# The products with ones of a channel norm inside the next step's products, and another split of the channel sum

**Trace summary.** How to read it: one execution, slowest core, us unless ns; L and a number is a source line. 1 busy time by engine, 2 the same in 40 slices (tenths; PEclk the granted TensorE clock), 3 DMA queues, 4 the chain that set the end, 5 groups by cost and what they waited for, 6 DMA issues and landing times.

```text
span 3072.5 us, 42634 instructions
## 1 busy us (share of the span) xinstructions
PE 3005.4 (98%) x16775; PEld 2575.4 (84%) x16775; DVE 1547.6 (50%) x2760; ACT 1080.4 (35%) x1978; POOL 611.1 (20%) x597
## 2 busy tenths in 40 slices
PE   8988999999999999999999999999999999999998
PEld 7767778888888888888888888888899999899976
DVE  8987754445797740003398762002379765200023
ACT  5765442234355530003255532001335543300012
POOL 4962100000482000000086000000048300100001
PEclk9999999999999999999999999999999999999999
DMA  8865678898654355556655454556565434455543
GB/s 302 276 239 179 230 251 291 289 304 299 230 192 164 132 210 188 195 194 207 220 191 191 138 190 181 192 192 217 189 204 175 158 128 177 149 173 175 178 164 118
DMA packets 173159, 620.09 MB, mean 202 GB/s; under 512 B 20528, under 2 KB 23344, under 8 KB 172448
## 3 DMA queue, kind: packets, MB, share of 16 engines
q1 hardware_dynamic: 172000, 616.96, 58.6%
q10 hardware_dynamic: 960, 0.40, 0.0%
HBM read 478.05 MB, written 139.33 MB: 201 GB/s over the span
## 4 chain that ended last, share of the span: by engine, by line
PE 84%; DVE 8%; issue 2%; DMA 2%; ACT 2%; POOL 2%; SPq 0%; ACTq 0%; POOLq 0%; DVEq 0%
PE PS L915 57%; PE PS L975 7%; PE PS L977 7%; PE PS L976 7%; DVE PS L1712 2%; PE PS L1086 2%; PE PS L1115 1%; PE PS L1071 1%; PE PS L949 1%; DVE w_lo L1934 1%; POOL y L814 1%; DMA out_y_prompt<-x 1%; PE PS L894 1%; DVE pc L1828 1%; DVE pc L1861 1%
## 5 line engine op out<-in xcount | busy, mean ns | idle before, releaser
L915 PE MATMUL PS<-h_hi,w_hi 128*128 128x512 f32 (+2 forms) x3328 | 1059.5, 351 | 10.0 <-DVE u L1996 4.0
L915 PE MATMUL PS<-h_lo,w_hi 128*128 128x512 f32 (+2 forms) x3328 | 1051.3, 349 | 0.0
L915 PE MATMUL PS<-h_hi,w_lo 128*128 128x512 f32 (+2 forms) x3328 | 1051.1, 349 | 0.0
L915 PEld LDWEIGHTS PS<-h_hi,w_hi 128*128 128x128 f32 x3328 | 588.9, 188 | 94.0 <-issue 15.0
L915 PEld LDWEIGHTS PS<-h_hi,w_lo 128*128 128x128 f32 x3328 | 588.9, 188 | 78.0
L915 PEld LDWEIGHTS PS<-h_lo,w_hi 128*128 128x128 f32 x3328 | 589.2, 188 | 77.2 <-issue 1.5
L814 POOL TENSOR_TENSOR y<-y,prod 128x512 f32<-128x512 f32 (+1 forms) x333 | 431.9, 1326 | 154.4 <-ACT prod L1399 141.2
L1712 DVE SCALAR_TENSOR_TENSOR PS<-u,dw,PS 128x512 f32<-128x512 f32 (+1 forms) x604 | 434.1, 766 | 7.0
L2144 DVE TENSOR_TENSOR f<-PS,tmp 128x512 f32<-128x512 f32 (+1 forms) x88 | 61.6, 700 | 745.2 <-PE PS L915 725.8
L1542 ACT ACTIVATE tmp<-PS 128x512 f32<-128x512 f32 (+1 forms) x88 | 53.3, 606 | 699.2 <-PE PS L915 678.8
L975 PE MATMUL PS<-w_hi,f_hi 128*128 128x512 f32 x704 | 275.4, 391 | 1.2 <-ACT ostash_d L1356 1.1
(11 more groups left out here) (247 smaller groups left out, 3631.1 us busy)
## 6 DMA issues: line engine op xcount, KB each, us to landing
w_lo<-lo_dram SPq DMA_DIRECT2D x372, 512.0 KB, 4.5
w_hi<-hi_dram SPq DMA_DIRECT2D x372, 512.0 KB, 3.6
w_raw<-in_w_stream SPq DMA_DIRECT2D x124, 512.0 KB, 4.6
hi_dram<-w_hi SPq DMA_DIRECT2D x124, 512.0 KB, 5.3
lo_dram<-w_lo SPq DMA_DIRECT2D x124, 512.0 KB, 5.1
x<-in_x_prompt SPq DMA_DIRECT2D x4, 2048.0 KB, 12.1
xs<-in_x_prompt SPq DMA_DIRECT2D x12, 512.0 KB, 5.4
out_y_prompt<-x SPq DMA_DIRECT2D x3, 2048.0 KB, 10.7
```

The costliest lines, as they stand in the source:

```text
L915: last = nc.tensor.matmul(PS[:, k0 + off, col:col + n], w, x[:, k, c0:c0 + n], start=first and k == 0, stop=stop and k == KT - 1)
```

**Old kernel.**

- time, median of 3 runs: 3078.64 us (3076.8 to 3081.72)
- profiled execution: 3074.33 us, span 3072.5 us
- TensorE busy: 3005.4 us (98%)
- VectorE busy: 1547.6 us (50%)
- ScalarE busy: 1080.4 us (35%)
- GpSimd busy: 611.1 us (20%)
- granted TensorE clock, mean: 0.997 of full speed

**Reference program.**

```python
def layernorm(x, g, b):
    xf = x.astype(jnp.float32)
    mu = jnp.mean(xf, axis=-1, keepdims=True)
    xc = xf - mu
    y = xc * lax.rsqrt(jnp.mean(xc * xc, axis=-1, keepdims=True) + EPS)
    return (y * g.astype(jnp.float32) + b.astype(jnp.float32)).astype(x.dtype)
...
def conv_branch(u_hist, w_dw, b_dw, ln_g, ln_b, w_pw):
    rhs = w_dw.reshape(CONV_WIDTH, 1, CONV_CHANNELS).astype(u_hist.dtype)
    y = lax.conv_general_dilated(u_hist, rhs, window_strides=(1,), padding='VALID',
                                 dimension_numbers=('NWC', 'WIO', 'NWC'),
                                 feature_group_count=CONV_CHANNELS) + b_dw
    y = jax.nn.silu(layernorm(y, ln_g, ln_b))
    return y @ w_pw
```

**Change tried.** Three things. In every block the products with ones no longer stand between two steps: the mean is multiplied inside the following feature-major step, ahead of its fourth of eight contraction tiles (nine products later, eighteen in the last block), and the squares likewise two steps on. VectorE adds its share of the tiles into a tile of its own, `rest_sum`, before it waits for GpSimd's part, and adds the two parts last. In the first block GpSimd sums four channel tiles (0, 1, 3, 5) and VectorE four (2, 4, 6, 7); in the others it stays six and two.

```diff
+        rest_sum = at("rest_sum", R_p, [P, YW])
...
+        def norm_beside(b):
+
+            return True
+
+        def summed_by_pool(b):
+
+            return (0, 2, 4, 1, 3, 5) if b else (0, 1, 3, 5)
...
                         for ct in (0, 2, 4):
-                            pool.wait_ge(conv_step, taps_done(b, ct))
+                            if ct in summed_by_pool(b):
+                                pool.wait_ge(conv_step, taps_done(b, ct))
                         for ct in (1, 3, 5):
                             pool.wait_ge(prod_used, adds_done(b, ct))
                         total = sq_sum[:, 0:yw]
-                        link(nc.gpsimd.tensor_tensor(total, y[:, 0, 0:yw], y[:, 2, 0:yw], ALU.add))
-                        for ct in (4, 1, 3):
+                        c0, c1, *others, last = summed_by_pool(b)
+                        link(nc.gpsimd.tensor_tensor(total, y[:, c0, 0:yw], y[:, c1, 0:yw], ALU.add))
+                        for ct in others:
                             link(nc.gpsimd.tensor_tensor(total, total, y[:, ct, 0:yw], ALU.add))
-                        nc.gpsimd.tensor_tensor(total, total, y[:, 5, 0:yw], ALU.add).then_inc(y_part, 1)
+                        nc.gpsimd.tensor_tensor(total, total, y[:, last, 0:yw], ALU.add).then_inc(y_part, 1)
...
-            def feature_major(b, s, x_hi, x_lo, parts, turn_between=None):
+            def feature_major(b, s, x_hi, x_lo, parts, turn_between=None, beside=None):
...
+                    if beside is not None and k == KT // 2 - 1:
+                        beside()
...
+                        ln = s - S_A - ln_shift(b)
                         if b or s >= 2:
-                            feature_major(b, s, h_hi, h_lo, groups(b))
+                            beside = None
+                            if norm_beside(b) and ln == 4:
+                                beside = lambda: channel_means(b, ypieces)
+                            if norm_beside(b) and ln == 6:
+                                beside = lambda: channel_squares(b, ypieces)
+                            feature_major(b, s, h_hi, h_lo, groups(b), beside=beside)
...
-                        ln = s - S_A - ln_shift(b)
-                        if ln == 3:
-                            if b:
-                                pe.wait_ge(pn_ok, post_tile(b - 1, tiles(b - 1) - 1, 1) + 1)
+                        if ln == 3 and b:
+                            pe.wait_ge(pn_ok, post_tile(b - 1, tiles(b - 1) - 1, 1) + 1)
+                        if ln == 3 and not norm_beside(b):
                             channel_means(b, ypieces)
-                        if ln == 5:
+                        if ln == 5 and not norm_beside(b):
                             channel_squares(b, ypieces)
...
             def sum_tiles(b):
 
-                total = sq_sum[:, 0:YW if ext(b) else T]
+                yw = YW if ext(b) else T
+                total, rest = sq_sum[:, 0:yw], rest_sum[:, 0:yw]
                 dve.wait_ge(conv_step, taps_before(b + 1))
+                c0, c1, *others = [ct for ct in range(KT) if ct not in summed_by_pool(b)]
+                link(TT(rest, y[:, c0, 0:yw], y[:, c1, 0:yw], ALU.add))
+                for ct in others:
+                    link(TT(rest, rest, y[:, ct, 0:yw], ALU.add))
                 dve.wait_ge(y_part, b + 1)
-                link(TT(total, total, y[:, 6, 0:YW if ext(b) else T], ALU.add))
-                TT(total, total, y[:, 7, 0:YW if ext(b) else T], ALU.add).then_inc(y_summed, 1)
+                TT(total, total, rest, ALU.add).then_inc(y_summed, 1)
```

**Forecast.** TensorE, 98% busy, was taken to bound the kernel, so only its idle time and order matter. Terms: -2.8 (block 0) + 2 x 1.8 (blocks 1, 2) + 2.0 (block 3) = +2.8 us, 3081.4 us; range 3074 to 3086.

**Outcome.** Slower: a run takes 0.66% more time than it did.

| | before | after |
|---|---|---|
| time, median | 3079.11 us (4 runs) | 3098.87 us (3095.65 to 3099.73, 4 runs) |
| ratio, 95% interval | | 1.0066 [1.0053, 1.0078] |
| span of the profiled execution | 3072.5 us | 3097.4 us |
| TensorE busy | 3005.4 us | 3016.3 us |

The change makes the kernel slower by about 20 us, 0.66%. That lies outside the predicted range. TensorE executes the same products; the longer span is idle time of TensorE (67.1 us before, 81.1 us after) and products that take longer (10.9 us more busy time).

The account below looks back on a forecast made before the run.

Parts of the forecast that it names:

- 5.6 us of new waits in the later blocks: Later blocks: TensorE loses 1.8 us in each of blocks 1 and 2, and 2.0 us in block 3.
- The sum was ready in the later blocks, so nothing is removed there: Later blocks: the channel sum was already ready, so the change removes no wait of TensorE.
- The mean comes 2.0 us later and TensorE loses 1.8 us at the transposes of probabilities in the second and the third block: Blocks 1 and 2: mean nine products (2.0 us) later; with about 0.2 us of slack TensorE loses 1.8 us in each.
- the normalising starts 2.0 us later: Later blocks: VectorE already waited 3.41 us for the mean, 0.33 us for the squares; its normalising starts about 2.0 us later.
- In the last block the wait of 2.69 us for the gate grows by 2.0 us: Block 3: TensorE's 2.69 us wait for ScalarE's gate, behind the same chain, grows by 2.0 us.
- the strongest way to a clear loss: Longer waits also restart TensorE slowly, some 1.3 us each, giving about 3086 us; slower by over 0.2% had chance 0.08.
- The first block gains up to 5.9 us, gives most of it back at the first transposes and keeps 2.8 us: Block 0: removed sum wait and slow restart gain up to 5.9 us; waiting at first probability transposes leaves about 2.8 us.
- 4 x 0.69 = 2.8 us: First block: four VectorE additions of about 0.69 us follow the last tap, putting the sum near 185.0 instead of 187.9.

**Why the prediction was wrong: the late mean also holds up ScalarE's read of a gate result.**

The main cause: in the three later blocks the change makes the products of the channel mean and of the squares nine products, 2 us each, later. TensorE then waits in new places, 12.8 us in all, and behind several of these waits it runs at half clock, four times at a cost of about 1.7 us, which is nearly all of the other 7.7 us that these blocks lose. With the products put back between the steps in the later blocks alone, and all else as changed, the kernel took 3077.03 us beside 3076.61 us for the kernel before, ratio 1.0007 [0.9998, 1.0016], where the full change has 1.0066 [1.0053, 1.0078].

The prediction was a loss of 2.8 us: 5.6 us of new waits in the later blocks, nothing for the clock, and 2.8 us won in the first block.

- "The sum was ready in the later blocks, so nothing is removed there": right. The product of the mean ran without a wait there before and after.
- "The mean comes 2.0 us later and TensorE loses 1.8 us at the transposes of probabilities in the second and the third block": right in place and size; these waits are 1.83 and 1.85 us, and had not been there.
- The step that failed: "the normalising starts 2.0 us later" was followed only along the chain through VectorE, to the probabilities. ScalarE works in order, and behind its eight squares of this norm stand copies of the values and then the read of a gate result. In the second block that read moved from 944.49 to 948.01 us, 2.0 us of it relative to TensorE's own position. TensorE needs the PSUM bank under it two steps later. Before, the read was over 0.5 us ahead of that need, and nearly all of this margin was the squares' product between the steps (0.46 us); moved into the next step it no longer stands ahead of the wait. The result is a wait of 1.93 us in each later block that no term of the sum held. When ScalarE read that one result ahead of its last three squares and all else was as changed, the waits were gone, the ratio was 1.0032 [1.0019, 1.0044], and in the traces the three later blocks lost 9.7 us instead of 20.5 us. So about half of the loss is this one read. The Trainium skill says in "TensorE: Matmul & The Clock Gate", section "Architectural detail: the array is 16× 32×32, not 1× 128×128", that ScalarE's and VectorE's queues are strictly first in, first out; the trace agrees: a result ready at about 941.4 was read at 948.01, behind squares that were themselves waiting.
- The squares' product did more harm than forecast, too. The prediction counted one delay of 2.0 us for both products. In the second block VectorE got the squares 7.3 us later than before (953.53 against 946.21, of which 1.5 us are an older lag): 2.0 us for its place in the step, 1.93 us for the gate wait ahead of it, 1.7 us for the products at half clock. With only the squares late the kernel took 3088.02 us (1.0044 [1.0029, 1.0059]), with only the mean late 3084.36 us (1.0024 [1.0014, 1.0034]); the two add up to the whole.
- "In the last block the wait of 2.69 us for the gate grows by 2.0 us": it grew by 2.5 us to 5.19 us, and 1.93 us and 0.82 us of other waits came on top.
- The half clock stood in the prediction as the strongest way to a clear loss, 1.3 us each and 3086 us in all, and not in the sum. It came four times around the norms of the later blocks and cost about 1.7 us each time. By the starts of the same products blocks two to four lose 5.9 + 7.5 + 7.1 = 20.5 us, beside the 20 us of the medians; 12.8 us of that are waits and 7.7 us the rest, nearly all half clock. The length of a wait does not say where it comes: equal waits brought it on in one place and not in another. But the trace before shows it behind the wait of 4.53 us, so it should have had a price in the sum:

```profile
187.90:190.90 3.00, 2.98 (x5) 1.74 (x6) 3.00 (x5) 0.00 (x0) 0.00 (x0) 0.53 0.40 150
```

- "The first block gains up to 5.9 us, gives most of it back at the first transposes and keeps 2.8 us": it gained 5.2 us and kept nothing (0.1 us further behind in the two traces). It gave the gain back two steps on, at the same gate read, which the sum left out here too: TensorE waits 4.03 us for it and is then at half clock. With that read moved ahead of ScalarE's last three squares the first block kept 2.9 us in the trace. The additions also took longer than reckoned: 3.84 us from 183.53 to 187.37 instead of 4 x 0.69 = 2.8 us. One of them took 1.67 us, while an addition of GpSimd beside it took 1.65 us instead of 1.29 us; why is not shown. With the new sum alone and both products between the steps in all blocks the wait for the sum fell to 2.69 us; the times show neither a gain nor a loss (0.9998 [0.9989, 1.0008]).
- Not explained: at the start of the last block TensorE falls 2.8 us further behind, waiting for `u` (0.77 us before, 2.10 us after), again with a stretch at half clock. Every kernel with the new sum has a wait of 1.56 to 2.12 us there. In the kernel with the later blocks put back it is 2.12 us and TensorE falls 2.9 us behind, and its time is within 0.16% of that before; so this is not in the 20.5 us, and whether it costs anything in the medians is open. The 1.3 us in the first 20 us of the profiled execution lies ahead of all that was changed.

**What to carry to other kernels.**

When an instruction is moved back to fill idle time, list everything that each engine has in its queue behind the work that this instruction releases, not only the longest chain of data: here a read of a PSUM bank stood behind the squares and was worth half of the loss. Ask also what the moved instruction had covered in its old place. And do it only where there was a wait: the first block had one of 4.53 us, the three others had none, and there the change could only cost. Even in the first block the gain of 5.2 us was lost at that read, two steps on.

**What the runs showed of the hardware.**

- Half clock followed waits of about 2 us. The granted clock fell behind waits of 1.93, 1.93 and 1.85 us (second and third block after) and of 2.10 us (start of the last block), and stayed at full speed behind one of 1.93 us in the last block and behind those of 1.83 and 1.80 us in the kernel with only the squares late. The gate wait of the last block was 2.69 us before, with the clock at full speed behind it, and 2.66 us in the kernel with only the new sum, with the clock at half. The length of the last wait alone does not say whether the clock falls; a fall cost about 1.7 us, nearly as much as the wait itself.
- A product of fp32 with ones in the midst of a step's accumulation into another bank disturbed neither the accumulation's pace nor the clock: from its start to that of the second product behind it were 1.10 us inside a step and 1.10 us between two steps, and with it inside the step TensorE was busy for 16.00 of 16.00 us at full clock.
